# Row broadcasts of the decay sums as two fp32r products instead of one fp32 product

### Which function is being tuned?

```python
def segsum(a):
    q = a.shape[-1]
    x = jnp.broadcast_to(a[..., None], a.shape + (q,))
    x = jnp.where(jnp.tril(jnp.ones((q, q), bool), -1), x, 0.0)
    s = jnp.cumsum(x, axis=-2)
    return jnp.where(jnp.tril(jnp.ones((q, q), bool)), s, -jnp.inf)

def ssd_chunked_scan(x, dt, a, bm, cm, h0):
    ...
    adt = (dt * a).reshape(b, nc, q, h).transpose(0, 3, 1, 2)
    a_cs = jnp.cumsum(adt, axis=-1)
    decay_in = jnp.exp(segsum(adt))
    y_diag = jnp.einsum('bclhn,bcshn,bhcls,bcshp->bclhp', cc, bc, decay_in, xdt)
    ...
    y_off = jnp.einsum('bclhn,bchpn,bhcl->bclhp', cc, h_enter, jnp.exp(a_cs))
```

### Which lines change?

`adt` is split into an fp32r high part `adth` and a low part `adtl` on VectorE, the triangles are copied to an fp32r tile `trr` once a layer, and each fp32 product of `rows` becomes two fp32r products that accumulate in the same PSUM columns. `dtv` and `dte` now share their place in SBUF with the two new small tiles.

```diff
--- before.py
+++ after.py
@@ -326,6 +326,7 @@
                 rst = sb("rst", [P, 4, T], where=b)
             ee = sb("ee", [P, 2, 4 * P], where=a)
             eb = sb("eb", [P, 2, 4 * P], where=a)
+            trr = sb("trr", [P, 2, P], F32R, where=a)
         with ExitStack() as a:
 
             junk_ffn = sb("junk_ffn", [P, 2, D], where=a)
@@ -363,8 +364,11 @@
         nmb = sb("nmb", [P, 2, 2])
         rsm = sb("rsm", [P, 2, 2])
         rcp = sb("rcp", [P, 3])
-        dtv = sb("dtv", [P, 48])
-        dte = sb("dte", [P, 48])
+        with ExitStack() as a:
+            dtv = sb("dtv", [P, 48], where=a)
+            dte = sb("dte", [P, 48], where=a)
+        adth = sb("adth", [P, 48], F32R)
+        adtl = sb("adtl", [P, 48], F32R)
         dtt = sb("dtt", [P, 48])
         adt = sb("adt", [P, 48])
         sm = sb("sm", [P, 144])
@@ -462,6 +466,8 @@
         dt_raw = sem("dt_raw")
         dt_log = sem("dt_log")
         adt_done = sem("adt_done")
+        adt_split = sem("adt_split")
+        tri_ready = sem("tri_ready")
         sm_done = sem("sm_done")
         ede_done = sem("ede_done")
         wdc_done = sem("wdc_done")
@@ -992,11 +998,15 @@
                     pe.wait_ge(e_done, count(l, NY, y_ - 1))
                 else:
                     pe.wait_ge(xt_in, count(l, NCH, NCH - 1))
+                    pe.wait_ge(adt_split, l + 1)
+                    pe.wait_ge(tri_ready, l + 1)
                 for d, bank in enumerate((mix5, mix6)):
                     for i in range(4):
                         col = 16 * c + SSD_H * d + 4 * g + i
-                        last = mm(bank[:, P * i:P * i + P], adt[:, col:col + 1].to_broadcast([P, P]), tri[d],
-                                  start=True, stop=True)
+                        out = bank[:, P * i:P * i + P]
+                        mm(out, adth[:, col:col + 1].to_broadcast([P, P]), trr[:, d, :], start=True, stop=False)
+                        last = mm(out, adtl[:, col:col + 1].to_broadcast([P, P]), trr[:, d, :],
+                                  start=False, stop=True)
                 last.then_inc(bc_done, 1)
 
             def scan_out(l, y_):
@@ -1710,6 +1720,10 @@
                     stt(out=adt[:, :].rearrange("p (c h) -> p c h", c=NCH), in0=dtt[:, :].rearrange("p (c h) -> p c h", c=NCH),
                         scalar=-1.0, in1=eal[:, :].unsqueeze(1).to_broadcast([P, NCH, 16]), op0=ALU.mult,
                         op1=ALU.mult).then_inc(adt_done, 1)
+
+                    dve.wait_ge(adt_done, l + 1)
+                    step.then(nc.vector.tensor_copy(adth[:, :], adt[:, :]))
+                    tt(adtl[:, :], adt[:, :], adth[:, :].bitcast(F32), ALU.subtract).then_inc(adt_split, 1)
                 if s == 3:
                     dve.wait_ge(misc_done, count(l, NMISC, M_SM))
                     nc.vector.tensor_copy(sm[:, :], mz[:, 0:144]).then_inc(sm_done, 1)
@@ -1746,6 +1760,9 @@
                     if s == SLOT_S - 1:
                         dve.wait_ge(xt_in, count(l, NCH, NCH - 1))
                         dve.wait_ge(wdc_done, l + 1)
+                        for d in range(2):
+                            last = nc.vector.tensor_copy(trr[:, d, :], tri[d])
+                        last.then_inc(tri_ready, 1)
                     weighted(l, s - SLOT_S + 1)
                 if s == SLOT_X + HEADS:
                     dve.wait_ge(ors_done, l + 1)
```

### What did one profiled run look like?

One profiled execution on the slowest core, in us unless ns is written; L12 is line 12 of the kernel. 1 busy time (PEld: TensorE's weight loads), 2 busy tenths in 40 slices (PEclk: granted clock), 3 DMA queues, 4 the chain that ended last, 5 costly groups with the idle time before them and its releaser, 6 DMA issues.

```text
span 1433.7 us, 20178 instructions
## 1 busy us (share of the span) xinstructions
PE 1349.9 (94%) x7702; PEld 1296.8 (90%) x7702; DVE 1058.4 (74%) x1853; ACT 651.9 (45%) x1031; POOL 155.8 (11%) x179
## 2 busy tenths in 40 slices
PE   5899999999997999999979999999999799999995
PEld 4798788899997999999969988899999799999995
DVE  5789877578756999999966787626877588888332
ACT  4643444544446444542345335454444654454331
POOL 0066000000310000000111800000021100000001
PEclk8999999999998999999989999999999999999998
DMA  9456434322343455557734562332224244444431
GB/s 364 135 203 216 153 127 160 126 89 89 104 129 105 163 163 175 165 180 249 261 133 132 182 229 74 102 105 89 76 94 131 98 157 153 138 156 129 132 122 44
DMA packets 58289, 208.94 MB, mean 146 GB/s; under 512 B 6737, under 2 KB 8913, under 8 KB 56785
## 3 DMA queue, kind: packets, MB, share of 16 engines
q1 hardware_dynamic: 55648, 197.52, 41.4%
q0 software_dynamic: 2544, 10.14, 2.0%
HBM read 203.95 MB, written 3.68 MB: 145 GB/s over the span
## 4 chain that ended last, share of the span: by engine, by line
PE 64%; DVE 22%; issue 6%; ACT 6%; DMA 1%; POOL 1%; SPq 0%; ACTq 0%; DVEq 0%; POOLq 0%
PE acc L787 19%; PE acc L789 18%; PE acc L788 18%; DVE wl L1423 6%; DVE junk_ffn L1477 4%; PE mix L1020 2%; PE mix L998 2%; DVE cv L1549 2%; DVE cv L1551 2%; DVE junk_front L1477 1%; ACT cv L1141 1%; PE mix L925 1%; DVE gates L1588 1%; DMA head<-in_whead_dram 1%; ACT wh L1102 1%
## 5 line engine op out<-in xcount | busy, mean ns | idle before, releaser
L787 PE MATMUL acc<-hh,wh 128*128 128x386 f32 x1600 | 561.7, 351 | 27.1 <-DVE hl L1428 21.2
L789 PE MATMUL acc<-hh,wl 128*128 128x386 f32 x1600 | 549.4, 343 | 0.0
L788 PE MATMUL acc<-hl,wh 128*128 128x386 f32 x1600 | 548.8, 343 | 0.0
L1423 DVE TENSOR_TENSOR wl<-raw,wh 128x1024 fp32r<-128x1024 f32 (+1 forms) x280 | 344.1, 1230 | 160.9 <-ACT wh L1102 158.8
L1102 ACT ACTIVATE wh<-raw 128x1024 fp32r<-128x1024 f32 (+1 forms) x280 | 291.1, 1041 | 149.6 <-PE acc L789 149.6
L787 PEld LDWEIGHTS acc<-hh,wh 128*128 128x128 f32 x1600 | 306.5, 192 | 38.1 <-issue 22.4
L788 PEld LDWEIGHTS acc<-hl,wh 128*128 128x128 f32 x1600 | 308.4, 193 | 2.7
L789 PEld LDWEIGHTS acc<-hh,wl 128*128 128x128 f32 x1600 | 307.1, 192 | 0.0
L787 PE MATMUL acc<-ah,wh 128*128 128x386 f32 x352 | 119.3, 339 | 0.0
L788 PE MATMUL acc<-al,wh 128*128 128x386 f32 x352 | 119.2, 339 | 0.0
L789 PE MATMUL acc<-ah,wl 128*128 128x386 f32 x352 | 119.1, 338 | 0.0
(11 more groups left out here) (233 smaller groups left out, 1591.6 us busy)
## 6 DMA issues: line engine op xcount, KB each, us to landing
raw<-in_wstream_dram SPq DMA_DIRECT2D x248, 512.0 KB, 3.6
rawm<-in_wstream_dram SPq DMA_DIRECT2D x80, 512.0 KB, 3.9
raw<-in_wstream_dram SPq DMA_DIRECT2D x32, 448.0 KB, 3.4
head<-in_whead_dram SPq DMA_DIRECT2D x8, 1024.0 KB, 13.9
crow<-in_cvec_rows_dram POOLq DMA_DIRECT2D x2, 1024.0 KB, 7.2
out_y_dram<-gates POOLq DMA_DIRECT2D x8, 193.0 KB, 2.7
prm<-in_par_dram POOLq DMA_DIRECT2D x2, 591.5 KB, 4.9
x<-in_xs_dram SPq DMA_DIRECT2D x1, 1024.0 KB, 8.3
```

The source lines that it names most:

```text
L787: mm(out, sh, mhi, start=start, stop=False)
L788: mm(out, sh, mlo, start=False, stop=False)
L789: return mm(out, sl, mhi, start=False, stop=stop)
L1423: tt(wl[:, s, 0:n], raw[:, raw_slot(u), 0:n], wh[:, s, 0:n].bitcast(F32), ALU.subtract).then_inc(lo_done, 1)
```

### What were the times without the change?

| what | value |
|---|---|
| median of 3 runs | 1437.79 us (1434.54 to 1438.02) |
| profiled execution: its own time, and its span | 1435.48 us, 1433.7 us |
| TensorE matmul busy | 1349.9 us, 94% |
| VectorE busy | 1058.4 us, 74% |
| ScalarE busy | 651.9 us, 45% |
| granted clock, whole run | 0.974 |
| TensorE busy from 285 to 320 us | 35.00 us, clock 1.00 |
| VectorE busy from 285 to 320 us | 24.89 us |
| L998, all records: count, busy, mean of one | 192, 24.4 us, 280 ns |
| idle of TensorE ahead of L998 | 1.7 us in all |

### Faster or slower?

About level: a run takes 0.25% more time than it did.

| | before | after |
|---|---|---|
| median | 1436.0 us (1434.54 to 1438.52, 13 runs) | 1439.82 us (1438.17 to 1442.03, 13 runs) |
| ratio of after to before | | 1.0025, 95% interval 1.0016 to 1.0033 |
| profiled execution: its own time, its span | 1435.48 us, 1433.7 us | 1440.38 us, 1438.6 us |
| mean granted clock of the profiled execution | 0.974 | 0.969 |
| TensorE matmul busy | 1349.9 us | 1355.6 us |

What follows compares the result with a forecast made beforehand. TensorE was taken to bound the kernel where the row broadcasts lie, with slack on VectorE. The sum was 1437.8 us before + 1.3 for the products + 0.4 for split and copies = 1439.5 us, range 1433 to 1459 us.

Steps and rivals of the forecast that it cites:

- The load of 128x128 weights sets the pace: Row broadcasts on TensorE: 0.107 to 0.12 us for each fp32r pass, a pair 0.213 to 0.24 us, so no gain.
- Up to 2.6 us lost on the products: 96 fp32 products in 12 calls of `rows`, each 0.027 us dearer as an fp32r pair at most; 1.3 us in the sum.
- The split and the copies lie well ahead of their use: Split on VectorE and triangle copies: a few operations a layer, under 1 us; 0.4 us in the sum.
- The slow rival: Fp32r products of 128 columns take 0.213 us each, 192 take 40.9 us, kernel 1458 us; slower by over 0.3% had 0.28.
- The fast one: Weight loads hidden in `rows`, 0.067 us a product, saves 7.5 us, kernel 1430 us; faster by over 0.3% had 0.14.

### Why was the prediction right, and where it was not?

The prediction said 1439.5 us, no change worth the name; measured were 1439.82 us, ratio 1.0025. The main point held, the sum behind it only in part. **The main cause of the outcome: the change leaves the number of weight loads as it was, 16 in each call of `rows`, which makes the row broadcasts, and the passes of TensorE start 0.112 us apart on either kind of product. The twelve calls, edges included, take 29.20 us before and 29.13 us after.** The small loss comes from elsewhere. Shown is 0.46 us of extra wait of TensorE in each layer, 0.9 us in all, behind the work added on VectorE; more of it goes with a slightly lower granted clock, whose cause is open (about 0.96 us for each 0.001). With the split of the decays (`adth`, `adtl`) on VectorE and the copies of the triangles in place, but the fp32 products of before, the kernel took 1439.86 us, 2.4 us above before beside it; the whole change was 3.8 us above its own.

That the forecast came within 0.3 us is luck. It started from the median of three runs, 1437.8 us, where 13 runs gave 1436.0 us; it added 1.7 us where 3.8 us were measured, and 1.3 of the 1.7 us were for a loss on the products that isn't there.

1. *The load of 128x128 weights sets the pace, so a pair of fp32r products costs as much as the fp32 product.* The price was right, and the columns were rightly left out of it. The fp32r products of the calls follow each other every 0.112 us; the two passes of an fp32 product 0.110 to 0.113 us. Twelve of sixteen products widened from 128 to 256 columns moved the step from 0.112 to 0.116 us only. With the low part and so half the products left out, twelve calls took 11.51 us instead of 22.23. That it is the load and not a fixed cost of each product is shown less directly: no run gave fp32r products smaller weights. But in the trace of before fp32 passes with weights of 64 columns, of two heads in turn, start 0.055 us apart. The Trainium skill, "TensorE: Matmul & The Clock Gate", section "LDWEIGHTS (loading the stationary operand)", gives the load time as the weights' columns divided by 1.2, in ns; for 128 columns that is an estimate of 107 ns. The traces agree with it as a pace: the loads follow each other every 0.112 us, though the record of one is 190 ns long. A step of 81 ns for 128 columns, which the same page gives under "Back-to-back issue gap", was not reached here by fp32r, with 0.112 us: the measurement decides.

2. *Up to 2.6 us lost on the products, 1.3 us in the sum.* This term was mis-sized: it is nothing. The 0.106 us of the prediction was the mean over a call of fp32 passes whose last step, into the unit behind, is 0.03 us; the step after that is 0.26 us. The passes themselves were 0.112 us apart, as the new products are. From first product to the unit's first the calls did grow, from 21.47 to 22.23 us, but measured from the product ahead of a call to the third one behind it, twelve calls take 29.13 us after and 29.20 us before. The prediction also took 1.70 us for every call of before; that holds for the first of each layer, the others take 1.81 us.

3. *The split and the copies lie well ahead of their use and cost under 1 us, 0.4 us in the sum.* The amount was near, the reason wrong. They lie ahead of their own use, but VectorE does its work in order, and behind the split of the decays stands the scaling of the softmax, for which TensorE already waits: 1.87 us before, 2.33 us after, in both layers, so 0.9 us. Each of the five kernels with the split at this place showed the 2.33 us in both layers, each of the three others 1.87 us. That VectorE has slack was read from 285 to 320 us, not from the slot in which the split runs.

4. *The clock* had no term. Within each kernel's own runs 0.001 of mean granted clock goes with 0.8 to 1.3 us. The runs after have a mean of 0.9695 and 1439.86 us; 48 later runs of before have 0.9710 and 1437.43 us. At 0.96 us for each 0.001, the slope over all kernels' runs, the clock accounts for 1.4 us of these 2.4 us and 1.0 us is left (0.5 to 1.5 us). That this is about the two waits doesn't prove that it is they, since kernels without the longer wait are left with nearly as much, as said below. Nor were the 48 runs made beside those of after; of the 13 that were, no clock is on record.

5. *The slow rival, 0.213 us for a short fp32r product and 1458 us,* was refuted by the 0.112 us. *The fast one, loads hidden, 0.067 us a product and 1430 us,* was refuted by the same number.

What stays open: why the mean clock is lower. One stretch at the lower level, some 3.4 us long, follows the longer wait in layer 0 in each of the five profiles that have it. In layer 1 the clock from 872 to 886 us is as low, 0.76, behind the short wait as behind the long one, and only the one trace of before has 0.88 there, but its mean clock of 0.974 is as high as any of its kernel's. With the split made later, where VectorE is idle, the wait and the clock of layer 0 were as before, and the kernel still took 1441.71 us, with runs from 1436.5 to 1445.6 us; and the copies alone, with no longer wait in slot 2, took 1439.74 us. At equal clock these two are still 0.9 and 0.8 us above before, each with an uncertainty of about 0.5 us, and no trace of them shows where; the one trace of the later split is of one of the shorter runs, 1437.0 us. And of the 4.9 us between the two profiled spans, 1.95 us arose in the first 100 us, where nothing of the change has run; with the split and the copies but fp32 products that start was 0.78 us faster than in the trace of before. One pair of traces is not enough for differences of this size.

### What carries over to other kernels?

Before you replace a product by cheaper ones, count its weight loads, not its columns: when every product has new 128x128 weights, 128 columns cost nearly as much as 256 (0.112 and 0.116 us), and splitting one fp32 product into two fp32r ones leaves the number of loads as it was. A gain would need fewer loads: the low part left out, if the accuracy bears it (8.3 us of 1439.82 here), or, which no run tried, weights that serve more columns. And a small operation on an engine that works in order is priced by what stands behind it in the queue, not by when its own result is needed. Last, look at the granted clock of a profiled run before you compare it: here the only trace of before was taken at 0.974, while its kernel has 0.971 in the mean, so a part of what seems added after may be missing from that trace by chance.

### What did the runs show of the hardware?

- Passes on new 128x128 weights follow each other every 0.112 us (fp32 pass, 128 columns), 0.111 to 0.112 us (fp32 pass, 24 columns, between the first and the last step), 0.112 us (fp32r, 128 columns), 0.116 us (fp32r, 256 columns) and 0.18 us (fp32r, 386 columns), all at a granted clock of 1.00, the 2.4 GHz level.
- fp32 passes with 64 columns of weights and 128 moving columns, two heads in turn, start 0.055 us apart at a granted clock of 1.00, the passes of one head 0.109 us apart.
- Where TensorE goes from fp32 to fp32r products the record's steps are uneven: 0.03 and then 0.26 us behind a call of fp32 products, and 0.24 us instead of 0.11 us behind the first fp32r product of a layer's first call. Over each such edge the sum is nearly the same.
- In layer 0, waits of TensorE that differ by 0.46 us went with a change of the granted clock: behind the wait of 2.33 us the clock was 0.86 from 177 to 189 us in each of five profiles, behind the wait of 1.87 us 1.00 in each of three. In layer 1 it didn't: from 872 to 886 us the clock was 0.76 with the short wait as well, in two of three profiles.
- The mean granted clock of one kernel differs between executions: 0.967 to 0.974 in 48 runs of before, and 0.001 of it goes with 0.8 us of time (0.8 to 1.3 us in the other kernels).
